# GpSimd, not VectorE, sums the logarithms between chunk middles in the recurrent heads

## The chip, the cores and the metric

One Trainium2 chip runs the program on 8 cores at once. Every core computes one sample of the batch, so the cores do the same work on other data and exchange nothing. The metric is the device time of the slowest core in microseconds. The time before is the median of three runs.

## What is computed

The reference is a two-layer block on 2048 latent tokens and a prefix of 256 context tokens, width 1024. Layer 0 mixes differential softmax attention with four bidirectional recurrent heads (HGRN2); layer 1 is a chunked gating and convolution layer. The change lies in the recurrent heads:

```
def step(S, inp):                       # one chunk of 64 tokens
    qb, kb, vb, gb = inp                # gb = log of the forget gate
    G = jnp.cumsum(gb, axis=2)
    diff = G[:, :, :, None, :] - G[:, :, None, :, :]
    decay = jnp.exp(jnp.where(mask, diff, -jnp.inf))
    A = jnp.einsum('bhtk,bhsk,bhtsk->bhts', qb, kb, decay)
    o = einsum('bhts,bhsv->bhtv', A, vb) + einsum('bhtk,bhkv->bhtv', qb * exp(G), S)
    S_new = exp(G_last)[..., None] * S + einsum('bhsk,bhsv->bhkv', kb * exp(G_last - G), vb)
```

The scan runs forward and backward, over 36 chunks (4 of context and 32 latent), for 4 heads with keys and values of width 128.

## The kernel before

Each core runs stages one after the other: the projections, the attention, the recurrent heads, and then the tail (output projection, second layer). Every engine has its own instruction stream, written out by hand, and the engines are joined by semaphores.

In the recurrent heads a **pair** `a` (0 to 19) is a head `h = a // 5` and a position `p = a % 5`: a block of tokens for the forward direction and one for the backward direction. A block has 512 tokens (8 chunks), or 256 (4 chunks, the context) at `p = 0`. Exponentials are taken relative to the middle of each chunk (element 31 of 64), and the state is carried from chunk middle to chunk middle, so a factor `m` between neighbouring middles is needed for every chunk. Its logarithm, `marg`, is the sum of what is left of the chunk before (G at 63 less G at 31) and G at 31 of this chunk. For the backward direction it takes two more small operations through `lall`.

Every engine walks through **steps** `s`; `HGRN_STEP` is the order of the kinds of work in a step. The kinds `f`, `q`, `lf` and `scan` treat pair `s`; `mid`, `E` and `qg` treat pair `s-1`; `T`, `A` and `U0`/`U1` treat pair `s-2`; `O`, `SS` and `fin` are outputs of a finished block, in two of five steps. In a step:

- TensorE: `f` (gate projection, L769), `T` (transposes, L786), `ada` (L843), `U0` (L816), `q` (L777), `A` (L796), `O` (L829, L835), `U1`, `SS` (L855).
- ScalarE: copy of the transposes (L881), `f` (three functions, L892, L896, L900), `E` (exponential of `marg` into `m`, L918; then for each direction L924, the positive exponential `Ep`, and L925, the negative one `Em`), `O` (square, L941), `q` (L932), `lf` (logarithm of the gate, L907), `SS` (L947, L949).
- VectorE: `mid` (L981 to L992), `ada` (L1038), `U0` (state updates, L1020), `A` (masking, L1001), `qg` (q times exponential, two of 128x512, L1033), `scan` (cumulative sums, L1051 and L1053), `U1` (L1020), `fin` (L1058).
- GpSimd: `mid` (loads of weights where they are due, then the subtraction of the chunk middle from G, twice, L1094), `ada` (the issue of a weight load, L129), `E` (the key product `kg`, twice, L1102), `U0` and `U1` (products of states with `m`, `Smid`, twice each, L1120), `fin` (L1108).

The semaphores around the change: `G` counts scans. `mid1`, `mid2` and `marg` order the small operations among themselves, and `marg` also releases L1094 on GpSimd and L918 on ScalarE. `sub` (from L1094) releases `Ep` and `Em` and the next scan; `Ep` releases `qg`, `Em` releases `kg`; `lf` releases the scan. ScalarE does `lf` of pair `s` only behind `E` of pair `s-1`.

Of the kernel before, what the change touches and what calls it, by code (L numbers as in the profile page):

```python
# [125 lines left out]
def load_later(k, n):  # L126
    l, c = ADA_LATER[n // 2]
    lo = c * 512 + (n % 2) * 256
    k.pool.dma_start(out=k.wa2[n % 2], in_=k.adaw_d[l].rearrange("(k p) n -> p k n", p=128)[:, :, lo:lo + 256]).then_inc(k.s["wa2%d" % (n % 2)], 16)  # L129
# [438 lines left out]
def pair_blocks(p):  # L568

    return (p, (5 - p) % 5)  # L570


def block_tokens(b):
    return (0, 256) if b == 0 else (CTX + (b - 1) * 512, 512)


def group_chunks(g, d):

    if d == 0:
        return [4 * g + j for j in range(4)]  # L580
    return [3 - j for j in range(4)] if g == 0 else [39 - 4 * g - j for j in range(4)]


def pair_groups(p):
# [9 lines left out]
HGRN_STEP = {  # L594
    "pe": (("v", 0), ("gate", 0), ("f", 0), ("T", 0), ("ada", 0), ("U0", 0), ("q", 0), ("A", 0), ("mods", 0), ("O", 0), ("U1", 0), ("SS", 0)),
    "act": (("v", 0), ("gate", 0), ("T", 0), ("f", 0), ("E", 0), ("mods", 0), ("O", 0), ("q", 0), ("lf", 0), ("SS", 0)),
    "dve": (("mid", 0), ("ada", 0), ("U0", 0), ("A", 0), ("qg", 0), ("scan", 0), ("U1", 0), ("fin", 0)),
    "pool": (("mid", 0), ("ada", 0), ("E", 0), ("U0", 0), ("U1", 0), ("fin", 0)),
}

# [45 lines left out]
def hgrn_order(engine):  # L646

    for t in V_ORDER[:V_FIRST]:
        yield "v", 0, t
    for n in range(GATES_FIRST):  # L650
        yield "gate", n // 4, n % 4 + 1
    for s in range(N_PAIRS + 6):
        if engine == "dve" and N_PAIRS + 2 <= s < N_PAIRS + 4:
            for c in range(3):
                yield "wo", 3 * (s - N_PAIRS - 2) + c, 0
        for name, late in HGRN_STEP[engine]:
            yield from step_events(name, s - late)
    if engine == "dve":
        for c in (6, 7):
            yield "wo", c, 0  # L660
# [40 lines left out]
def hgrn_uses(bk):  # L701

    us = HgrnUses(bk)
    for what, a, i in hgrn_order("pe"):
        us.step(what, a, i)
    return us
# [7 lines left out]
def load_wB(k, h):  # L714
    k.pool.dma_start(out=k.wB[h % 2], in_=k.ewB_d[h].rearrange("p (g k c) -> p g k c", g=3, k=8)).then_inc(k.s["wB%d" % (h % 2)], 16)
# [236 lines left out]
def dve_hgrn(k):  # L952
    dve, w, s = k.dve, k.w["dve"], k.s
# [13 lines left out]
    for what, a, i in hgrn_order("dve"):  # L967
        h, p, par = a // 5, a % 5, a % 2
        nt = 256 if p == 0 else 512
        nch = nt // 64  # L970
        G3 = [k.G[d][:, 0:nt].rearrange("p (c l) -> p c l", l=64) for d in range(2)]
        if what == "mid":
            bf, bb = pair_blocks(p)
            cf, cb = block_tokens(bf)[0] // 64, block_tokens(bb)[0] // 64
            lfb = k.lf[par][1][:, 1:1 + nt].rearrange("p (c l) -> p c l", l=64)
            marg = k.marg[par]
# [5 lines left out]
            dve.tensor_copy(out=k.lstb[1][:, cb:cb + nch].unsqueeze(2), in_=G3[1][:, :, 31:32])
            if p == 0:
                dve.tensor_copy(out=k.lstb[1][:, 36:37].unsqueeze(2), in_=G3[1][:, 0:1, 31:32])
            dve.tensor_tensor(out=k.lall[:, 0:nch].unsqueeze(2), in0=G3[1][:, :, 63:64], in1=lfb[:, :, 63:64], op=ALU.add).then_inc(s["mid1"], 1)
            w.wait_ge(s["mid1"], a + 1)
            lo = 0 if p else 1
            dve.tensor_tensor(out=marg[:, 0, lo:nch].unsqueeze(2), in0=G3[0][:, lo:nch, 31:32], in1=k.lstb[0][:, cf + lo - 1:cf + nch - 1].unsqueeze(2), op=ALU.add)
            dve.tensor_tensor(out=k.lall[:, 8:8 + nch].unsqueeze(2), in0=k.lall[:, 0:nch].unsqueeze(2), in1=G3[1][:, :, 31:32], op=ALU.subtract).then_inc(s["mid2"], 1)
            w.wait_ge(s["mid2"], a + 1)  # L990
            hi = nch if p else 3
            dve.tensor_tensor(out=marg[:, 1, 0:hi], in0=k.lall[:, 8:8 + hi], in1=k.lstb[1][:, cb + 1:cb + 1 + hi], op=ALU.add).then_inc(s["marg"], 1)  # L992
        elif what == "A":
            for d in range(2):
                u = of["A", a, d]
                b = pair_blocks(p)[d]
# [1 line left out]
                if h >= 1:  # L998
# [3 lines left out]
                                  in1=k.tri[:, d, :].unsqueeze(1).to_broadcast([128, 4, 128]), op=ALU.mult).then_inc(s["free%d" % u.bank], 1)  # L1002
        elif what == "U":
# [3 lines left out]
            for n in range(4):  # L1007
                for d in range(2):
# [3 lines left out]
                    c = group_chunks(i, d)[n]  # L1012
# [52 lines left out]
def pool_hgrn(k):  # L1065
    pool, w, s = k.pool, k.w["pool"], k.s
    us = hgrn_uses(k.bk["pool"])
    of = us.of
    for n in range(2):
        load_later(k, n)  # L1070
    pool.memset(k.epsB, EPS)
    pool.memset(k.onesM, 1.0)
    pool.memset(k.oneB, 1.0).then_inc(s["oneB"], 1)
    for par in range(2):
        z = pool.memset(k.lf[par][1][:, 0:1], 0.0)
    z.then_inc(s["lf_zero"], 1)
    for what, a, i in hgrn_order("pool"):
        h, p, par = a // 5, a % 5, a % 2
        nt = 256 if p == 0 else 512
        nch = nt // 64  # L1080
        if what == "mid":
            if p == 0 and 1 <= h < 3:
                for d in range(2):
                    u = of["f", a - 1, d]
                    w.wait_ge(s["full%d" % u.bank], u.full)
                load_wB(k, h + 1)
            if a == N_PAIRS - 1:
                w.wait_ge(s["sg"], 2 * N_PAIRS)
                load_wC(k)
            w.wait_ge(s["marg"], a + 1)  # L1090
            for d in range(2):
                G3 = k.G[d][:, 0:nt].rearrange("p (c l) -> p c l", l=64)
                out = k.lf[par][d][:, 1:1 + nt].rearrange("p (c l) -> p c l", l=64)
                pool.tensor_tensor(out=out, in0=G3, in1=G3[:, :, 31:32].to_broadcast([128, nch, 64]), op=ALU.subtract).then_inc(s["sub"], 1)  # L1094
        elif what == "E":
            if a >= 1:
                for u in [of["T", a - 1]] + ([of["A", a - 1, 0], of["A", a - 1, 1]] if (a - 1) % 5 else []):
                    w.wait_ge(s["full%d" % u.bank], u.full)
            for d in range(2):
                w.wait_ge(s["lf"], 2 * a + d + 1)  # L1100
                w.wait_ge(s["Em"], 2 * a + d + 1)
                pool.tensor_tensor(out=k.kg[d][:, 0:nt], in0=k.sig[par][d][:, 0:nt], in1=k.lf[par][d][:, 1:1 + nt], op=ALU.mult).then_inc(s["kg"], 1)  # L1102
        elif what == "fin":
            u, n = of["O", a, i], of["n", a, i]
            y, ug = k.yT[:, 4 + a, (i - 1) * 512:i * 512], of["gate", a, i]
            w.wait_ge(s["free%d" % ug.bank], ug.after)
            w.wait_ge(s["free%d" % u.bank], u.after)
            pool.tensor_tensor(out=y, in0=k.osq[n % 2], in1=y, op=ALU.mult).then_inc(s["fin"], 1)  # L1108
        elif what == "ada" and a + 2 < len(ADA_STEPS):
            u = of["ada", a]  # L1110
            w.wait_ge(s["full%d" % u.bank], u.full)
            load_later(k, a + 2)
        elif what == "U" and i >= 1:
            for d in range(2):
                c0 = min(group_chunks(i, d))
                w.wait_ge(s["S%d" % d], 35 * h + 4 * i + 3)
                if h >= 1:
                    uo = of["O", h - 1, (c0 - 4) // 8 + 1]
                    w.wait_ge(s["full%d" % uo.bank], uo.full)
                pool.tensor_tensor(out=k.Smid[d][:, c0 - 4:c0, :], in0=k.Vin[d][:, c0 % 8:c0 % 8 + 4, :], in1=k.m[d][:, c0:c0 + 4].unsqueeze(2).to_broadcast([128, 4, 128]), op=ALU.mult).then_inc(s["Smid%d" % d], 1)  # L1120
# [31 lines left out]
def load_wC(k):  # L1152
    k.pool.dma_start(out=k.wC, in_=k.owC_d.rearrange("p (g k c) -> p g k c", g=3, k=8)).then_inc(k.s["wC"], 16)
# [680 lines left out]
```

## Time and profile before

| | before |
|---|---|
| time, median of 3 runs | 1196.9 us (1196.49 to 1197.29) |
| profiled execution, span of the slowest core (core 7) | 1192.8 us |
| spans of the 8 cores | 1186.7 to 1192.8 us |
| TensorE / VectorE / ScalarE / GpSimd busy | 84% / 58% / 57% / 42% |
| the recurrent steps on core 7, first scan to last scan | 519.3 to 794.3 us |
| end of the last output of the recurrent heads | 835.6 us |

How to read it: the profile is of one execution, on the slowest core; its times run from that core's first instruction. The time of a run is some 4 us longer than the span. An average over the whole span says little here, since the stages have different limits; the stretch from about 520 to 836 us is the one that holds the change. A duration of an instruction includes the time that it stands still once started.

### The profile page before, as it was taken

The page shows a single profiled execution, that of the slowest core. Times are in us where ns is not written, and L with a number is a line of the kernel's source. Part 1 is how long each engine was busy: PE and PEld are TensorE (multiplying, and loading weights), DVE is VectorE, ACT ScalarE, POOL GpSimd, SP SyncE. Part 2 cuts the span into 40 slices and gives each one's busy share as a digit, 9 for nine tenths or more (in the row PEclk, how much of TensorE's full clock was granted, in tenths as well). Part 3 has the DMA queues.
Part 4 walks back from the last instruction along what each step waited for, and adds up shares of the span by engine and source line. Part 5 has one row for each costly group of instructions (what it writes and reads, how often), then busy time and mean ns, then how long its engine had stood idle before and what let it go on. Part 6 is the DMA issues. An engine that isn't in the chain of part 4 may idle for free.

```text
span 1192.8 us, 21809 instructions; the slowest of 8 cores (1186.7 to 1192.8 us)
## 1 busy us (share of the span) xinstructions
PE 1004.8 (84%) x7453; PEld 529.0 (44%) x7453; DVE 688.1 (58%) x1500; ACT 684.5 (57%) x985; POOL 504.4 (42%) x475
## 2 busy tenths in 40 slices
PE   1589999999999999998785765734799997899998
PEld 0244554555565556444343343422344443344443
DVE  3359896244334433225979989896476664255343
ACT  1056666999999999368777585852234443222200
POOL 2279995111111111124857766685345453123100
PEclk9899999999999999998798796966799998899999
DMA  9971210400000000244241411157933324420168
GB/s 206 156 161 54 72 36 1 72 2 1 2 16 2 2 2 2 54 54 54 37 63 19 63 19 19 20 109 169 236 102 106 110 90 106 71 71 19 71 212 281
DMA packets 44797, 87.64 MB, mean 73 GB/s; under 512 B 4848, under 2 KB 29584, under 8 KB 43536
## 3 DMA queue, kind: packets, MB, share of 16 engines
q0 software_dynamic: 26544, 29.36, 17.0%
q1 hardware_dynamic: 18144, 56.89, 15.3%
q8 instruction: 60, 0.98, 0.3%
q14 instruction: 49, 0.40, 0.1%
HBM read 98.81 MB, written 16.79 MB: 97 GB/s over the span
## 4 chain that ended last, share of the span: by engine, by line
PE 63%; DVE 14%; issue 9%; DMA 5%; ACT 5%; POOL 3%; DVEq 1%; another core or an unknown queue 0%; ACTq 0%; POOLq 0%; SPq 0%
PE psum L477 13%; PE psum L1414 9%; PE psum L441 8%; PE psum L1249 6%; PE psum L1423 5%; DMA arena<-ada_w 3%; PE psum L777 3%; PE psum L749 2%; PE psum L285 2%; PE psum L288 2%; PE psum L758 2%; DVE arena L1020 2%; DMA arena<-x 2%; PE psum L299 2%; PE psum L293 2%
## 5 line engine op out<-in xcount | busy, mean ns | idle before, releaser
L492 ACT ACTIVATE arena<-psum 128x1024 bf16<-128x1024 f32 x288 | 266.2, 1108 | 7.9 <-PE psum L477 7.9
L477 PE MATMUL psum<-arena 128*128 128x129 bf16 x2304 | 184.1, 222 | 8.2 <-DVE arena L510 6.0
L477 PEld LDWEIGHTS psum<-arena 128*128 128x128 bf16 x2304 | 131.7, 98 | 77.0 <-issue 62.0
L441 PE MATMUL psum<-arena 64*128 64x512 bf16 x576 | 112.5, 388 | 2.0 <-DVE arena L364 1.2
L1414 PE MATMUL psum<-arena 128*128 128x512 bf16 x512 | 112.9, 384 | 0.0
L548 POOL TENSOR_TENSOR arena<-arena 128x4 f32<-128x4 f32 x16 | 16.1, 1008 | 218.4 <-DVE arena L532 218.4
L1120 POOL TENSOR_TENSOR arena<-arena 128x512 bf16<-128x512 f32 x64 | 87.4, 1385 | 29.4 <-DVE arena L1020 29.4
L1249 PE MATMUL psum<-arena 128*128 128x512 bf16 x384 | 87.9, 386 | 0.0
L1414 PEld LDWEIGHTS psum<-arena 128*128 128x128 bf16 x512 | 50.6, 99 | 61.8 <-issue 2.8
L1020 DVE SCALAR_TENSOR_TENSOR arena<-arena,psum 128x128 f32<-128x128 f32 x272 | 73.3, 339 | 7.9 <-PE psum L816 4.5
L816 PE MATMUL psum<-arena 64*128 64x128 bf16 x288 | 18.0, 256 | 69.2 <-DVE arena L1020 59.0
L769 PE MATMUL psum<-arena 128*128 128x512 bf16 (+1 forms) x320 | 72.6, 386 | 1.4 <-ACTq L109 1.4
L1222 PE MATMUL psum<-arena 128*128 128x512 bf16 x256 | 61.4, 396 | 4.8 <-POOL arena L1108 4.8
L1509 POOL TENSOR_TENSOR arena<-arena 128x512 bf16<-128x512 f32 x16 | 26.1, 1629 | 92.8 <-DVE arena L1481 92.8
L390 POOL TENSOR_TENSOR arena<-arena 128x1024 bf16<-128x1024 f32 x18 | 42.4, 2356 | 39.3 <-DVE arena L340 39.1
L1102 POOL TENSOR_TENSOR arena<-arena 128x512 bf16<-128x512 f32 (+1 forms) x40 | 48.2, 1218 | 25.4 <-ACT arena L925 16.9
L510 DVE COPY arena<-psum 128x390 f32<-128x390 f32 (+1 forms) x48 | 21.9, 512 | 63.2 <-PE psum L477 63.2
L538 DVE COPY arena<-psum 128x512 bf16<-128x512 bf16 x16 | 6.8, 425 | 89.1 <-PE psum L452 89.1
L1249 PEld LDWEIGHTS psum<-arena 128*128 128x128 bf16 x384 | 37.6, 99 | 43.3 <-issue 3.1
L1283 ACT ACTIVATE arena<-arena 128x1024 bf16<-128x1024 f32 x16 | 16.9, 1058 | 68.0 <-DVE arena L1321 68.0
L1423 PE MATMUL psum<-arena 128*128 128x512 bf16 x256 | 55.4, 379 | 0.0
L402 POOL TENSOR_TENSOR arena<-arena 128x16 f32<-128x16 f32 (+1 forms) x18 | 50.0, 2775 | 12.6 <-DVE arena L357 12.6
(189 smaller groups left out, 1987.7 us busy)
## 6 DMA issues: line engine op xcount, KB each, us to landing
arena<-x SPq DMA_DIRECT2D x32, 512.0 KB, 4.6
out<-arena SPq DMA_DIRECT2D x32, 512.0 KB, 5.2
arena<-ada_w POOLq DMA_DIRECT2D x16, 512.0 KB, 5.8
arena<-out SPq DMA_DIRECT2D x16, 512.0 KB, 5.7
arena<-ada_w POOLq DMA_DIRECT2D x4, 1024.0 KB, 31.7
arena<-even_w_A POOLq DMA_DIRECT2D x4, 1024.0 KB, 57.6
arena<-even_w_out SPq DMA_DIRECT2D x8, 512.0 KB, 6.5
arena<-odd_w_D POOLq DMA_DIRECT2D x4, 1024.0 KB, 13.2
```

The source lines that it names most:

```text
L402: pool.tensor_tensor(out=k.qrs[t % 2][:, lo:16], in0=k.qss[t % 2][:, lo:16], in1=k.mh[:, lo:16], op=ALU.pow).then_inc(s["qrs"], 1)
L441: mm = pe.matmul(k.bank(3 + 2 * (g % 2) + m), lhsT=k.qkT[rows, 4 + b // 4, j * 128:(j + 1) * 128], rhs=k.qkT[rows, b // 4, q0:q0 + 512], s ...
L477: mm = pe.matmul(acc_of(k, m, t)[:, 0:129], lhsT=k.Et[g % 3][:, m * 512 + t * 128:m * 512 + (t + 1) * 128], rhs=k.vaug[:, j, b // 4, 0:129 ...
L492: e = act.activation(out=k.Et[g % 3], in_=k.psum[:, 3 + 2 * (g % 2):5 + 2 * (g % 2), :].rearrange("p b n -> p (b n)"), func=AF.Exp)
L769: mm = pe.matmul(k.bank(u.bank)[:, 0:nt], lhsT=k.wB[h % 2][:, 1 + d, c, :], rhs=k.hT[:, c, t0:t0 + nt], start=(c == 0), stop=(c == 7))
L1020: dve.scalar_tensor_tensor(out=k.Vin[d][:, cn % 8, :], in0=k.Vin[d][:, c % 8, :], scalar=k.m[d][:, c:c + 1], in1=pu, op0=ALU.mult, op1=ALU ...
L1102: pool.tensor_tensor(out=k.kg[d][:, 0:nt], in0=k.sig[par][d][:, 0:nt], in1=k.lf[par][d][:, 1:1 + nt], op=ALU.mult).then_inc(s["kg"], 1)
L1120: pool.tensor_tensor(out=k.Smid[d][:, c0 - 4:c0, :], in0=k.Vin[d][:, c0 % 8:c0 % 8 + 4, :], in1=k.m[d][:, c0:c0 + 4].unsqueeze(2).to_broad ...
L1222: mm = pe.matmul(k.bank(u.bank), lhsT=k.yT[:, c, t * 128:(t + 1) * 128], rhs=k.o_wo[c][:, n * 512:(n + 1) * 512], start=(c == 0), stop=(c ...
L1249: mm = pe.matmul(k.bank(u.bank), lhsT=k.h1[:, c, i * 128:(i + 1) * 128], rhs=k.wC[:, g, c, :], start=(c == 0), stop=(c == 7))
L1414: mm = pe.matmul(k.bank(u.bank), lhsT=k.wD[j][:, g, c, :], rhs=k.h1[:, c, b * 512:(b + 1) * 512], start=(c == 0), stop=(c == 7))
L1423: mm = pe.matmul(k.bank(u.bank), lhsT=k.yT[:, c, i * 128:(i + 1) * 128], rhs=k.o_wo[c][:, n * 512:(n + 1) * 512], start=(c == 0), stop=(c ...
```

## The change

The seven small operations of `mid` (six where `p > 0`) leave VectorE. GpSimd does them, with the same operands, the same waits and the same semaphores, behind its weight loads and directly ahead of its own subtraction. `mid` disappears from VectorE's order in `HGRN_STEP`.

```diff
-    "dve": (("mid", 0), ("ada", 0), ("U0", 0), ("A", 0), ("qg", 0), ("scan", 0), ("U1", 0), ("fin", 0)),
+    "dve": (("ada", 0), ("U0", 0), ("A", 0), ("qg", 0), ("scan", 0), ("U1", 0), ("fin", 0)),
...
-        if what == "mid":
-            w.wait_ge(s["G"], 2 * (a + 1))
-            w.wait_ge(s["m"], 2 * (a - 1))
-            if a:
-                w.wait_ge(s["marg"], a)
-            dve.tensor_tensor(out=k.lstb[0][:, cf:cf + nch].unsqueeze(2), in0=G3[0][:, :, 63:64], in1=G3[0][:, :, 31:32], op=ALU.subtract)
...
+            w.wait_ge(s["G"], 2 * (a + 1))
+            w.wait_ge(s["m"], 2 * (a - 1))
+            if a:
+                w.wait_ge(s["marg"], a)
+            pool.tensor_tensor(out=k.lstb[0][:, cf:cf + nch].unsqueeze(2), in0=G3[0][:, :, 63:64], in1=G3[0][:, :, 31:32], op=ALU.subtract)
+            pool.tensor_copy(out=k.lstb[1][:, cb:cb + nch].unsqueeze(2), in_=G3[1][:, :, 31:32])
+            if p == 0:
+                pool.tensor_copy(out=k.lstb[1][:, 36:37].unsqueeze(2), in_=G3[1][:, 0:1, 31:32])
+            pool.tensor_tensor(out=k.lall[:, 0:nch].unsqueeze(2), in0=G3[1][:, :, 63:64], in1=lfb[:, :, 63:64], op=ALU.add).then_inc(s["mid1"], 1)
+            w.wait_ge(s["mid1"], a + 1)
+            lo = 0 if p else 1
+            pool.tensor_tensor(out=marg[:, 0, lo:nch].unsqueeze(2), in0=G3[0][:, lo:nch, 31:32], in1=k.lstb[0][:, cf + lo - 1:cf + nch - 1].unsqueeze(2), op=ALU.add)
+            pool.tensor_tensor(out=k.lall[:, 8:8 + nch].unsqueeze(2), in0=k.lall[:, 0:nch].unsqueeze(2), in1=G3[1][:, :, 31:32], op=ALU.subtract).then_inc(s["mid2"], 1)
+            w.wait_ge(s["mid2"], a + 1)
+            hi = nch if p else 3
+            pool.tensor_tensor(out=marg[:, 1, 0:hi], in0=k.lall[:, 8:8 + hi], in1=k.lstb[1][:, cb + 1:cb + 1 + hi], op=ALU.add).then_inc(s["marg"], 1)
             w.wait_ge(s["marg"], a + 1)
```

## Rows read from the trace of the kernel before

**Rows 1.** The page: the span, and section 1, busy time of each engine.
```profile
span 1192.8 us, 21809 instructions; the slowest of 8 cores (1186.7 to 1192.8 us)
...
PE 1004.8 (84%) x7453; PEld 529.0 (44%) x7453; DVE 688.1 (58%) x1500; ACT 684.5 (57%) x985; POOL 504.4 (42%) x475
```

**Rows 2.** Busy time by stretches of 50 us: PE, PEld, DVE, ACT, POOL.
```profile
750.00:800.00 50.00, 29.04 (x270) 17.02 (x268) 46.12 (x99) 34.41 (x64) 36.67 (x30) 0.80 0.22 52
```

**Rows 3.** Groups by line on VectorE, 440 to 930 us: busy us, mean ns.
```profile
L985 DVE TENSOR_TENSOR arena<-arena 128x8 f32<-128x8 f32 x16 | 15.3, 955 | 0.0
```

**Rows 4.** Who waited for the last small operation, L992: us in total, times.
```profile
  POOL arena L1094: 24.7, 20
  ACT arena L918: 20.3, 9
```

**Rows 5.** Timeline of VectorE around pair 9: start us, us, engine, line, operation.
```profile
656.34 1.01 DVE L985 TENSOR_TENSOR arena<-arena 128x8 f32<-128x8 f32 x1
657.46 0.17 DVE L988 TENSOR_TENSOR arena<-arena 128x8 f32<-128x8 f32 x1
...
661.50 5.25 DVE L1033 TENSOR_TENSOR arena<-arena 128x512 bf16<-128x512 f32 x2
666.85 0.69 DVE L1051 TENSOR_TENSOR_SCAN arena<-arena 128x256 f32<-128x256 f32 x1
```

**Rows 6.** Timeline of GpSimd around pair 9.
```profile
655.27 2.05 POOL L1120 TENSOR_TENSOR arena<-arena 128x512 bf16<-128x512 f32 x2 [2.50 <-DVE arena L1020]
658.12 2.07 POOL L1094 TENSOR_TENSOR arena<-arena 128x512 f32<-128x512 f32 x2 [0.80 <-DVE arena L992]
660.14 0.94 POOL L129 DMA_DIRECT2D arena<-ada_w  x1
661.11 2.49 POOL L1102 TENSOR_TENSOR arena<-arena 128x512 bf16<-128x512 f32 x2
663.56 2.03 POOL L1120 TENSOR_TENSOR arena<-arena 128x512 bf16<-128x512 f32 x2
```

**Rows 7.** Timeline of ScalarE around pair 9.
```profile
658.18 0.35 ACT L918 ACTIVATE arena<-arena 128x8 f32<-128x8 f32 x2 [4.06 <-DVE arena L992]
...
661.56 1.08 ACT L907 ACTIVATE arena<-arena 128x256 f32<-128x256 f32 x2
```

**Rows 8.** Groups by line and shape on GpSimd: busy us, mean ns.
```profile
L1094 POOL TENSOR_TENSOR arena<-arena 128x512 f32<-128x512 f32 x32 | 33.2, 1057 | 18.1 <-DVE arena L992 18.1
...
L396 POOL TENSOR_TENSOR arena<-arena 128x1 f32<-128x1 f32 x18 | 9.8, 547 | 2.7
...
L1094 POOL TENSOR_TENSOR arena<-arena 128x256 f32<-128x256 f32 x8 | 4.8, 614 | 6.6 <-DVE arena L992 6.6
...
L394 POOL TENSOR_SCALAR arena<-arena 128x1 f32<-128x1 f32 x18 | 3.4, 190 | 8.2 <-ACT arena L234 6.9
```

**Rows 9.** Timeline of GpSimd in the tail: an operation that waits for the one before.
```profile
870.40 0.19 POOL L1366 TENSOR_SCALAR arena<-arena 128x1 f32<-128x1 f32 x1 [3.09 <-ACT arena L1283]
870.74 0.55 POOL L1368 TENSOR_TENSOR arena<-arena 128x1 f32<-128x1 f32 x1
```

**Rows 10.** Timeline of VectorE, pair 11.
```profile
688.45 3.03 DVE L1033 TENSOR_TENSOR arena<-arena 128x512 bf16<-128x512 f32 x1 [0.27 <-ACT arena L924]
692.96 1.23 DVE L1051 TENSOR_TENSOR_SCAN arena<-arena 128x512 f32<-128x512 f32 x1 [1.48 <-ACT arena L907]
```

**Rows 11.** Timeline of GpSimd, pair 11.
```profile
688.41 2.51 POOL L1102 TENSOR_TENSOR arena<-arena 128x512 bf16<-128x512 f32 x2
```

**Rows 12.** Timeline of ScalarE: the exponential of `marg` in pair 3, pair 7.
```profile
573.39 0.30 ACT L918 ACTIVATE arena<-arena 128x8 f32<-128x8 f32 x2
...
629.04 0.31 ACT L918 ACTIVATE arena<-arena 128x8 f32<-128x8 f32 x2
```

**Rows 13.** Timeline of ScalarE, pair 11: the second square.
```profile
690.44 0.60 ACT L941 ACTIVATE arena<-psum 128x512 f32<-128x512 f32 x1 [0.31 <-PE psum L835]
```

**Rows 14.** The chain that ended last, pair 19.
```profile
798.54 1.06 POOL arena L1094
```

More of the change, by code:

```diff
@@ L970, in dve_hgrn @@
         nch = nt // 64
-        G3 = [k.G[d][:, 0:nt].rearrange("p (c l) -> p c l", l=64) for d in range(2)]
-        if what == "mid":
[L973 to L976, printed above, removed]
-            w.wait_ge(s["G"], 2 * (a + 1))
-            w.wait_ge(s["m"], 2 * (a - 1))
-            if a:
-                w.wait_ge(s["marg"], a)
-            dve.tensor_tensor(out=k.lstb[0][:, cf:cf + nch].unsqueeze(2), in0=G3[0][:, :, 63:64], in1=G3[0][:, :, 31:32], op=ALU.subtract)
[L982 to L993, printed above, removed]
+        if what == "A":
             for d in range(2):
@@ L1089, in pool_hgrn @@
                 load_wC(k)
+            G3 = [k.G[d][:, 0:nt].rearrange("p (c l) -> p c l", l=64) for d in range(2)]
+            bf, bb = pair_blocks(p)
+            cf, cb = block_tokens(bf)[0] // 64, block_tokens(bb)[0] // 64
+            lfb = k.lf[par][1][:, 1:1 + nt].rearrange("p (c l) -> p c l", l=64)
+            marg = k.marg[par]
+            w.wait_ge(s["G"], 2 * (a + 1))
[14 more added lines that the diff above has]
+            pool.tensor_tensor(out=marg[:, 1, 0:hi], in0=k.lall[:, 8:8 + hi], in1=k.lstb[1][:, cb + 1:cb + 1 + hi], op=ALU.add).then_inc(s["marg"], 1)
             w.wait_ge(s["marg"], a + 1)
```

## The prediction

> **What bounds the kernel now.** I read the page first for the span of the slowest core and the engines' shares, 58% VectorE and 42% GpSimd [rows 1]. Averages decide nothing, so the busy time by stretches came next: in 750 to 800 us VectorE is busy 46.1 of 50 us and GpSimd 36.7 [rows 2]. VectorE looks like the bound there, and taking work from it looks right. Third, the groups by line show that this busy time is partly standing still. L985, an operation on 8 columns, takes 955 ns on average [rows 3], while L988 beside it needs 0.17 us [rows 5]. The timelines explain it: L985 of pair 9 starts at 656.34 and ends at 657.35; GpSimd's two L1120 end at 657.32 [rows 5, 6]. A VectorE operation with both inputs in SBUF stands until GpSimd's running operation is done. So `mid`, from 655.83 to 657.98, ends no earlier than GpSimd is free anyway.
>
> The Trainium skill (SBUF — State Buffer, section "SBUF: two separate sides") states it as an exclusive lock of a shared port pair that is held for a whole instruction, the loser blocking fully. That agrees with L985's 1.01 us.
>
> Fourth, the list of who waited for L992: GpSimd's L1094 in all 20 pairs, ScalarE's L918 in 9 [rows 4]. The loop of a step is scan, U1 on VectorE, `Smid` on GpSimd, `mid`, subtraction, `E` and `lf` on ScalarE, next scan. `mid` lies in this loop, and the question is by how much it gets longer or shorter there, not how busy VectorE is.
>
> **Part 1: time taken off VectorE.** Six or seven operations leave, some 2.2 us per pair (655.83 to 657.98 in pair 9). VectorE can then begin U0 that much earlier, as its inputs are there. But behind U0 and A comes `qg`, which needs `Ep`, and behind that the scan, which needs `lf`; both hang on the subtraction. The relief pays only where VectorE itself is late at the scan. In pair 11 it isn't: the scan waits 1.48 us for L907 [rows 10]. In pairs 4, 8, 9, 13, 14 and 18 it is: in pair 9 `lf` is done at 662.15 (first half of the 1.08 us from 661.56 [rows 7]) and the scan starts at 666.85 [rows 5].
>
> **Part 2: the price on GpSimd.** The trace before has no small addition on GpSimd. L1094 takes 1057 ns at 512 columns and 614 at 256 [rows 8]: 1.73 ns a column and 171 ns fixed, so 185 ns at 8 columns. A one-input operation on one column takes 190 [rows 8]. I take 0.2 us. The upper bound is L396, a power with two inputs, 547 ns on one column; its slope (about 0.16 us a column, from 1.0 us for four in the attention's groups) leaves some 0.4 us fixed. An operation that waits for the one before starts 0.15 us after its end (870.59 to 870.74 [rows 9]); there are three such hand-overs (`mid1`, `mid2`, `marg`). So D, from GpSimd free to subtraction, is 6 x 0.2 + 3 x 0.15 = 1.65 us; lower bound 6 x 0.17 + 0.3 = 1.3, upper 6 x 0.4 + 0.45 = 2.85.
>
> **Part 3: the delay of the subtraction.** Now it starts 0.2 to 0.8 us after GpSimd is free: 657.32 to 658.12 in pair 9, 0.80 [rows 6]. Its new start is GpSimd free plus D: 0.85 us later in pair 9, 1.1 where the gap is 0.5 (pairs 8, 13, 18), 1.3 to 1.4 where it is 0.2 (10, 19). Queued behind `mid` on GpSimd are the subtraction, the load issue L129 (a weight that is due a step later), `kg` and `Smid`; `kg` releases T on TensorE. The weight loads ahead of `mid` keep their place, so no transfer into wB or wC is moved.
>
> **Part 4: what each pair passes on.** After a subtraction at t, `Ep` ends at t+1.8 and t+2.9, `Em` at t+2.4 and t+3.5 and the first `lf` at t+4.25 (t+4.0 at 256 columns; 658.12 to 662.15 in pair 9 [rows 6, 7]); a scan that waits for it starts at t+4.45 or t+4.2.
> - Pairs 0 to 3 and 5: ScalarE comes to L918 2.5 us or more after the subtraction has begun (573.39 in pair 3 [rows 12], the subtraction at 570.83). Hidden: 0.
> - Pairs 6, 10, 11, 15, 16: ScalarE has squares and copies between `E` and `lf` that wait for TensorE; in pair 11 the second square waits 0.31 us [rows 13], the first 0.57. That hides 0.5 to 0.9 of 1 to 1.4 us. Left: 0.3 each, 1.5 together. Without that cover it would be 5.
> - Pairs 7, 12, 17: L918 starts 1.4 us behind the subtraction (629.04 in pair 7 [rows 12] against 627.68), and squares follow. Left: 0.1 each, 0.3, but see part 5 for pair 7.
> - Pairs 4, 8, 14, 18, where VectorE is late: new scan against old is (delay) + 4.45 or 4.2 less the old distance from subtraction to scan. 4: -0.75. 8: 645.42 + 4.45 against 650.07, -0.2. 14: -0.65. 18: +0.5. Together -1.1.
> - Pair 19: the subtraction at 798.54 is in the chain that ended last [rows 14]; of its 1.4 us, 1.3 goes through. What follows (outputs, the tail's x and weight loads) moves with it.
>
> **Part 5: the late `qg`.** In pair 9 VectorE's two L1033 take 5.25 us, of which 4.65 is the first one standing, while GpSimd runs two L1102 and two L1120 without a gap from 661.11 to 665.59 [rows 5, 6]. In pair 11 the second L1033 starts 0.04 us behind the first L1102 (688.45 against 688.41) and takes 3.03 until both are done [rows 10, 11]. A GpSimd run without gaps keeps VectorE out for all of it. It comes about when L129 delays `kg` until both `Em` are there: in pairs 6, 9, 11, 13. In the new order the first `qg` runs behind the second subtraction, but `Ep` (t+2.9) and L129's end (t+3.0) still leave the second `qg` those 0.04 us late in 9 and 13. It ends with the run: pair 9 at 658.97 + 3.0 + 4 x 1.04 + 0.55 = 666.7, the scan at 666.8: -0.05. Pair 13: +0.25. Pair 7, now just outside this pattern (there the second `Em` ends only 0.3 us before the first L1102), falls into it: the run ends at 635.7, the scan starts at 636.35 against 634.28: +2.1.
>
> Sum: 0 + 1.5 + 0.3 - 1.1 + 1.3 - 0.05 + 0.25 + 2.1 = 4.3 us on the span of 1192.8. The median lies 4.1 us above that span; with the same distance 1196.9 + 4.3 = 1201.2.
>
> **The rivals.**
> (a) Relief wins, faster. If the second `qg` gets in ahead of `kg` in pairs 9 and 13, their scans start at t+4.2 and t+4.45: 658.97 + 4.2 = 663.2 against 666.85 in pair 9, -3.7, and -3.2 in pair 13; pair 7 loses nothing. 4.3 - 3.65 - 3.45 - 2.1 = -4.9: 1192. For it: what decides is 0.04 us. Against: pairs 6 and 11 already have the new pattern (first `qg` early, second locked out).
> (b) Small operations cost twice, slower by more. At 0.33 us each D is 2.45 us and 0.8 more goes through in about 15 pairs, where covers are used up: +12 on top, 1213; at 0.4, 1219. For it: L396; against it the fixed 171 ns of L1094.
> The Trainium skill (GPSIMD Engine Reference, section "Engine selection") has two-input elementwise work about twice as slow on GpSimd as on VectorE; by that rule, applied to VectorE's undisturbed 0.17 us, this rival would be what happens.
> (c) Covers are enough, no change. If pair 7 stays outside the pattern and the TensorE-bound pairs pass on nothing, 4.3 - 2.1 - 1.5 = 0.7: 1197.6.
>
> **How the numbers follow.** What a measurement of this kernel can tell from no change is 0.2%, 2.4 us (1194.5 to 1199.3). Forecast 1201.2, own range 1198 to 1206: chance 0.45, of which 0.12 lies within the bound. (a) 0.2, (b) 0.2, (c) 0.15. Faster 0.2, same 0.12 + 0.15 = 0.27, slower 0.33 + 0.2 = 0.53. The range leaves out the far half of (a)'s side and what of (b) lies above 1213: 1192.5 to 1213.
>
> **What would show it.** Groups: the small operations on GpSimd near 200 ns; GpSimd busy up by some 25 us, VectorE's down by 40 or more. The subtraction 1.6 us after GpSimd is free in every pair. L1033 of over 2 us as the second of pairs 6, 7, 9, 11 and 13, not as the first. First to last scan longer by 3 us. I am wrong if the small operations take 0.35 us or more, if no L1033 stands in pair 9, or if VectorE's scans still come late with nothing holding them.

## The result and the profile after

The changed kernel takes 1199.15 us against 1196.51 us, medians of 12 runs each; the ratio is 1.0019, 95% interval 1.001 to 1.0028. By the ratio that is 2.3 us slower (1.2 to 3.4). The forecast was 4.3 us, and the prediction had put what can't be told from no change at 2.4 us, so the size lies just inside that bound, while the interval leaves zero out. Two of the changed kernel's 12 executions ran in a slower state of the chip (1229 and 1261 us); all ratios and intervals in this document are of the other executions alone.

The page of the profile after: the span and section 1, busy time by engine. It is of core 5, the slowest this time.

```profile
span 1196.5 us, 21808 instructions; the slowest of 8 cores (1187.2 to 1196.5 us)
## 1 busy us (share of the span) xinstructions
PE 1009.6 (84%) x7453; PEld 530.6 (44%) x7453; DVE 647.4 (54%) x1376; ACT 684.2 (57%) x985; POOL 519.4 (43%) x599
```

Against [rows 1] VectorE is busy 41 us less and has 124 instructions fewer; GpSimd has 124 more and is busy 15 us more. So the change does what it says. The prediction had expected some 25 us more on GpSimd: on core 7 the small operations do take 25.0 us in all, but GpSimd's state products (L1120 before, L1119 after) stand less, 82.1 us instead of 87.4. All that follows is of core 7, the core of the rows before. First its busy time by stretches (PE, PEld, DVE, ACT, POOL):

```profile
700.00:750.00 50.00, 31.02 (x289) 18.04 (x285) 40.09 (x82) 32.84 (x64) 39.29 (x59) 0.80 0.09 12
750.00:800.00 50.00, 30.72 (x262) 16.68 (x260) 36.94 (x69) 33.98 (x62) 35.51 (x45) 0.78 0.21 54
```

In 750 to 800 us VectorE was busy 46.1 us [rows 2] and is busy 36.9 now. It is no longer near its limit, and yet the kernel is no faster.

The groups on GpSimd by line and shape, 500 to 830 us (busy us, mean ns, idle before). L1093 is the subtraction, L1094 before; L1077 to L1088 are the small operations:

```profile
L1093 POOL TENSOR_TENSOR arena<-arena 128x512 f32<-128x512 f32 x32 | 33.2, 1057 | 2.3
...
L1077 POOL TENSOR_TENSOR arena<-arena 128x8 f32<-128x8 f32 x16 | 3.4, 215 | 5.8 <-DVE arena L1031 5.8
L1081 POOL TENSOR_TENSOR arena<-arena 128x8 f32<-128x8 f32 x16 | 3.4, 209 | 0.0
...
L1088 POOL TENSOR_TENSOR arena<-arena 128x8 f32<-128x8 f32 x16 | 3.2, 200 | 2.6 <-POOL arena L1085 0.4
```

The small addition that no row of before showed takes 200 to 215 ns, beside an estimate of 200. The idle time before the subtraction fell from 18.1 [rows 8] to 2.3 us: GpSimd now fills that time, and more, with the small operations.

The timeline of GpSimd around pair 9 (start us, us, engine, line, operation):

```profile
657.42 2.04 POOL L1119 TENSOR_TENSOR arena<-arena 128x512 bf16<-128x512 f32 x2 [0.58 <-DVE arena L998]
659.42 0.21 POOL L1077 TENSOR_TENSOR arena<-arena 128x8 f32<-128x8 f32 x1
...
660.88 0.20 POOL L1088 TENSOR_TENSOR arena<-arena 128x8 f32<-128x8 f32 x1 [0.43 <-POOL arena L1085]
661.22 2.07 POOL L1093 TENSOR_TENSOR arena<-arena 128x512 f32<-128x512 f32 x2
663.24 0.94 POOL L129 DMA_DIRECT2D arena<-ada_w  x1
664.20 2.49 POOL L1101 TENSOR_TENSOR arena<-arena 128x512 bf16<-128x512 f32 x2
666.66 2.03 POOL L1119 TENSOR_TENSOR arena<-arena 128x512 bf16<-128x512 f32 x2
```

GpSimd is free at 659.46 and the subtraction begins at 661.22, 1.76 us later (this pair and pair 13; 1.48 in most others), where it was 0.80 [rows 6]. The same stretch on VectorE (L998 is U1 and U0, L1020 before; L979 is A; L1011 is `qg`, L1033 before):

```profile
655.92 2.12 DVE L998 SCALAR_TENSOR_TENSOR arena<-arena,psum 128x128 f32<-128x128 f32 x8
657.97 0.15 DVE L1016 TENSOR_TENSOR arena<-psum,arena 128x2 f32<-128x2 f32 x1
659.15 1.90 DVE L998 SCALAR_TENSOR_TENSOR arena<-arena,psum 128x128 f32<-128x128 f32 x7 [1.03 <-PE psum L816]
...
661.53 1.28 DVE L979 TENSOR_TENSOR arena<-psum,arena 128x512 bf16<-128x512 f32 x2
663.10 0.74 DVE L1011 TENSOR_TENSOR arena<-arena 128x512 bf16<-128x512 f32 x1 [0.29 <-ACT arena L924]
```

Two things are to be seen. Between U1 and U0 VectorE now waits 1.03 us for TensorE's L816. And the first `qg`, which took 4.65 of the 5.25 us in [rows 5], now takes 0.74; the second one stands instead, from 664.24 to 669.25, behind the GpSimd run that begins at 664.20. The groups on VectorE, 540 to 830 us, first before, then after, show where its free time went:

```profile
L1020 DVE SCALAR_TENSOR_TENSOR arena<-arena,psum 128x128 f32<-128x128 f32 x272 | 73.3, 339 | 7.9 <-PE psum L816 4.5 <-issue 1.7 <-ACT arena L918 0.5
L1033 DVE TENSOR_TENSOR arena<-arena 128x512 bf16<-128x512 f32 x32 | 46.2, 1471 | 5.2 <-ACT arena L924 5.2
```

```profile
L998 DVE SCALAR_TENSOR_TENSOR arena<-arena,psum 128x128 f32<-128x128 f32 x272 | 73.6, 338 | 20.9 <-PE psum L816 19.0 <-POOL arena L1119 1.4 <-issue 0.2
L1011 DVE TENSOR_TENSOR arena<-arena 128x512 bf16<-128x512 f32 x32 | 49.2, 1539 | 21.6 <-ACT arena L924 21.4
```

Waiting ahead of U0 and U1 rose by 13.0 us and ahead of `qg` by 16.4 us. That is most of the some 41 us that VectorE was relieved of.

The length of the recurrent stage, from the start of the first scan to the end of the last output, tells the change apart from what differs ahead of it. It is read from the starts of the scans on all 8 cores: 315.0 us before, 318.4 after (means), so +3.4 us. The 8 cores of one profile scatter around their mean by some 1 to 1.6 us (2.4 in e3 below), so such a difference is good to about 0.5 us. By pair (distance from one scan to the next, after less before, mean of 8 cores; 19 is from the last scan to the end of the last output):

```
pair      0..2    3     4     5     6     7     8     9    10    11    12    13    14    15    16    17    18    19
after     +0.4  +3.0  -2.6  -0.2  +0.3  +1.5  -1.5  +0.2  -0.4  +0.3  -0.7  +1.0  -0.8  +0.9  +0.8  -0.1  +0.6  +0.7
```

### The profile page after: what moved, and what is told of

Its sections match the earlier page's. It is cut to its first block, busy times and chain, and to the rows that moved or that the text cites. A ratio compares the mean times of both kernels' runs of the same rounds, so it can differ in the third digit from the quotient of the medians.

```text
span 1196.5 us, 21808 instructions; the slowest of 8 cores (1187.2 to 1196.5 us)
## 1 busy us (share of the span) xinstructions
PE 1009.6 (84%) x7453; PEld 530.6 (44%) x7453; DVE 647.4 (54%) x1376; ACT 684.2 (57%) x985; POOL 519.4 (43%) x599
## 4 chain that ended last, share of the span: by engine, by line
PE 64%; DVE 12%; issue 7%; ACT 6%; POOL 6%; DMA 3%; another core or an unknown queue 0%; DVEq 0%; ACTq 0%; POOLq 0%
PE psum L477 13%; PE psum L1413 9%; PE psum L441 8%; PE psum L1248 7%; PE psum L1422 5%; DMA arena<-ada_w 3%; PE psum L777 3%; PE psum L749 2%; PE psum L288 2%; PE psum L285 2%; PE psum L758 2%; PE psum L299 2%; DVE arena L1352 2%; PE psum L293 2%; PE psum L769 2%
## 5 line engine op out<-in xcount | busy, mean ns | idle before, releaser
L1119 POOL TENSOR_TENSOR arena<-arena 128x512 bf16<-128x512 f32 x64 | 82.0, 1302 | 30.9 <-DVE arena L998 30.9
L998 DVE SCALAR_TENSOR_TENSOR arena<-arena,psum 128x128 f32<-128x128 f32 x272 | 73.7, 338 | 21.0 <-PE psum L816 18.9
L816 PE MATMUL psum<-arena 64*128 64x128 bf16 x288 | 18.0, 256 | 61.9 <-DVE arena L998 48.4
L1508 POOL TENSOR_TENSOR arena<-arena 128x512 bf16<-128x512 f32 x16 | 26.1, 1628 | 92.8 <-DVE arena L1480 92.8
L1011 DVE TENSOR_TENSOR arena<-arena 128x512 bf16<-128x512 f32 x32 | 49.3, 1540 | 21.3 <-ACT arena L924 21.2
L402 POOL TENSOR_TENSOR arena<-arena 128x16 f32<-128x16 f32 (+1 forms) x18 | 50.0, 2779 | 15.3 <-DVE arena L357 15.3
```

Source lines behind the costliest of these rows:

```text
L402: pool.tensor_tensor(out=k.qrs[t % 2][:, lo:16], in0=k.qss[t % 2][:, lo:16], in1=k.mh[:, lo:16], op=ALU.pow).then_inc(s["qrs"], 1)
L998: dve.scalar_tensor_tensor(out=k.Vin[d][:, cn % 8, :], in0=k.Vin[d][:, c % 8, :], scalar=k.m[d][:, c:c + 1], in1=pu, op0=ALU.mult, op1=ALU ...
L1011: dve.tensor_tensor(out=k.qg[h % 2][d][:, (b - 1) * 512:b * 512], in0=k.qf[:, (b - 1) * 512:b * 512], in1=k.G[d], op=ALU.mult).then_inc(s[ ...
```

## The experiments

Two quantities are read from each trace. The **path** is the time from the end of a pair's second scan to the start of its subtraction, mean of pairs 3 to 19 on 8 cores. **Standing** are q products (`qg`) of over 2 us. The **hand-over** is the part of the path from the moment that GpSimd is free to the start of the subtraction. The stage is again first scan to last output, as a difference to the kernel before. Each ratio is to the kernel before as it ran beside the run, 1193.15 to 1196.51 us.

```
run                          ratio   95% interval      path   stage   standing in pairs
before                                                 4.58     0     6 9 11 13
after                        1.0019  1.001  - 1.0028   5.43   +3.4    3 6 7 9 11 13 (3 on 7 cores, 7 on 6)
e4  after, gap               0.9965  0.9953 - 0.9977   5.40   -3.6    none
e5  before, gap              0.998   0.997  - 0.999    4.58   -2.7    none
e2  after, load issue late   1.0019  1.0009 - 1.0029   5.45   +2.8    none but pair 2, on 1 core
e3  after, five more         1.0102  1.0089 - 1.0115   6.26  +13.1    6 9 11 13 (3 on 3 cores, 7 on 6)
e9  after, two small         0.9939  0.9925 - 0.9952   4.37   -6.4    6 9 11 13
e6  GpSimd, early            0.9934  0.9919 - 0.995    4.46   -8.6    6 9 11 (13 on 6 cores)
e7  GpSimd, early, gap       0.9904  0.9889 - 0.9918   4.55  -11.6    none
e8  VectorE, early           1.0138  1.0122 - 1.0153   5.44  +14.9    3 6 7 9 11 13
e10 e6 with a delay          1.0     0.9991 - 1.0008   5.19   +1.0    6 9 11 13, 3 and 7 (on 7 cores)
e11 after, again             1.0015  1.0004 - 1.0026   5.43   +3.2    6 9 11 13, 3 and 7 (on 4 cores)
```

Theory A: the move trades a longer path for a relieved VectorE, and runs of GpSimd without a gap, which keep VectorE out, add to the loss. Theory B, its rival: every pair pays the longer hand-over, and a product that stands costs nothing, as it is made up for at once.

**A gap between the key products, in the changed kernel (e4) and in the kernel before (e5).** GpSimd's second key product waits for its first.

```diff
                 w.wait_ge(s["Em"], 2 * a + d + 1)
+                w.wait_ge(s["kg"], 2 * a + d)
                 pool.tensor_tensor(out=k.kg[d][:, 0:nt], in0=k.sig[par][d][:, 0:nt], in1=k.lf[par][d][:, 1:1 + nt], op=ALU.mult).then_inc(s["kg"], 1)
```

> The changed kernel with one more wait: GpSimd's second key product waits for its first, which opens a gap of some 0.15 us in GpSimd's run. Theory A (the loss is mostly VectorE's second q product standing behind a GpSimd run without gaps, in pairs 3, 7, 9 and 13, less what the scans get back by running alone): no q product over 2 us in any pair, pairs 3, 7, 9, 13 give back 1.9, 1.4, 2.5 and 2.5 us, 8 us in all, near 1191 us, clearly faster than before. Theory B (the loss is the longer hand-over from GpSimd free to subtraction, 1.48 instead of 0.2 to 0.8 us, in every pair; a product that stands is paid back at once): still 1198 to 1199 us, whatever happens to the q products.

> The kernel before with the same wait between the two key products. Theory A: the first q product of pairs 9 and 13 gets in behind the first key product and takes some 1.5 us instead of 4.65; the scans of these pairs start 2.5 us earlier and give 1.4 us of it back by sharing with the state products again: 2 us in all, near 1194.5 us. Theory B: no change, 1196.5 us.

Measured: 0.9965 and 0.998, that is -4.2 and -2.4 us against the kernel before, and 6.5 us less than the changed kernel. VectorE and GpSimd in pair 9 of e4:

```profile
660.50 1.81 DVE L1011 TENSOR_TENSOR arena<-arena 128x512 bf16<-128x512 f32 x1 [0.39 <-ACT arena L924]
662.41 1.57 DVE L1029 TENSOR_TENSOR_SCAN arena<-arena 128x256 f32<-128x256 f32 x1
663.91 1.46 DVE L1031 TENSOR_TENSOR_SCAN arena<-arena 128x256 f32<-128x256 f32 x1
```

```profile
660.46 2.97 POOL L1102 TENSOR_TENSOR arena<-arena 128x512 bf16<-128x512 f32 x2
663.40 2.81 POOL L1120 TENSOR_TENSOR arena<-arena 128x512 bf16<-128x512 f32 x2
```

The second q product again starts 0.04 us behind the key product (660.50 against 660.46), but it gets in between the two and takes 1.81 us instead of 5.01. So with the same order of arrival it is the gap that lets VectorE in. Theory A holds for the size of the gain (it expected 8 and 2 us in the two kernels). B's part is true too: pair 9 wins 3.4 us against the changed kernel, but pair 10 gives 1.7 of it back, and its scans now run beside L1120 and take 1.57 and 1.46 us where they took 0.69 and 0.67 alone. With the pair behind it, each pair of a standing product wins 1.1 us (3 and 4), 1.0 (7 and 8), 1.7 (9 and 10) and 2.4 (13 and 14). Without any standing product, the move itself is worth -3.6 + 2.7 = -0.9 us of the stage, little more than the scatter.

**The load issue behind the key products (e2).**

```diff
-    "pool": (("mid", 0), ("ada", 0), ("E", 0), ("U0", 0), ("U1", 0), ("fin", 0)),
+    "pool": (("mid", 0), ("E", 0), ("ada", 0), ("U0", 0), ("U1", 0), ("fin", 0)),
```

> The changed kernel with GpSimd's issue of the weight load (0.94 us, in 14 steps) behind the two key products instead of ahead of them. Theory A (this issue makes the key products run without a gap and so shuts VectorE out): no q product over 2 us, and as in the run with the wait between the key products some 7 us less than the changed kernel, near 1192 us; up to 3 us more if the state products behind the issue come late. Rival (the run without gaps comes about anyway): q products of over 2 us stay in pairs 9 and 13, 1199 us.

Measured: no product stands from pair 3 on, as A says. With the issue of 0.94 us ahead of them, both `Em` are done 0.73 us before the first key product of pairs 9 and 13 ends, and without it 0.28. But the time is that of the changed kernel, 1.0019, which A missed by some 4 us beyond its allowance. GpSimd behind pair 9's subtraction, and VectorE's scans:

```profile
666.22 0.94 POOL L129 DMA_DIRECT2D arena<-ada_w  x1
667.19 2.05 POOL L1119 TENSOR_TENSOR arena<-arena 128x512 bf16<-128x512 f32 x2
```

```profile
665.25 1.57 DVE L1029 TENSOR_TENSOR_SCAN arena<-arena 128x256 f32<-128x256 f32 x1
666.75 3.05 DVE L1031 TENSOR_TENSOR_SCAN arena<-arena 128x256 f32<-128x256 f32 x1
```

The state products start a microsecond later, both fall into the second scan, and this scan of 256 columns takes 3.05 us, where it takes 0.67 alone. Pair 9 wins 3.7 us against the changed kernel and pair 10 loses 3.4. The same happens in pairs 8 and 16, where the first scan of 512 columns takes 3.7 to 4.0 us on all 8 cores, and 1.2 alone. So the standing has moved from the q products to scans.

**A longer and a shorter hand-over (e3, e9).** Five more small operations into a spare tile (e3); or, in place of the whole block of six or seven with its waits, two small additions that don't depend on each other (e9). e9 leaves the real sums out, so its factors `m` are not those of the kernel, and only its times are read.

```diff
             pool.tensor_tensor(out=k.lstb[0][:, cf:cf + nch].unsqueeze(2), in0=G3[0][:, :, 63:64], in1=G3[0][:, :, 31:32], op=ALU.subtract)
+            for e in range(5):
+                pool.tensor_tensor(out=k.scr[:, 8 * e:8 * e + nch].unsqueeze(2), in0=G3[0][:, :, 63:64], in1=G3[0][:, :, 31:32], op=ALU.subtract)
```

```diff
-            pool.tensor_tensor(out=k.lstb[0][:, cf:cf + nch].unsqueeze(2), in0=G3[0][:, :, 63:64], in1=G3[0][:, :, 31:32], op=ALU.subtract)
...
-            pool.tensor_tensor(out=marg[:, 1, 0:hi], in0=k.lall[:, 8:8 + hi], in1=k.lstb[1][:, cb + 1:cb + 1 + hi], op=ALU.add).then_inc(s["marg"], 1)
+            lo, hi = (0, nch) if p else (1, 3)
+            pool.tensor_tensor(out=marg[:, 0, lo:nch].unsqueeze(2), in0=G3[0][:, lo:nch, 63:64], in1=G3[0][:, lo:nch, 63:64], op=ALU.add)
+            pool.tensor_tensor(out=marg[:, 1, 0:hi].unsqueeze(2), in0=G3[1][:, 0:hi, 63:64], in1=G3[1][:, 0:hi, 63:64], op=ALU.add).then_inc(s["marg"], 1)
```

> The changed kernel with five more small operations of the same kind on GpSimd (into a spare tile), behind the first small one: the hand-over from GpSimd free to subtraction goes from 1.48 to 2.3 or 2.4 us. Theory A (pairs 0 to 3 and 5 have cover, the pairs with copies and squares for some 0.5 us that is used up by now): 0.9 us is passed on in 12 to 14 of 20 pairs, 11 to 13 us, near 1211 us. Theory B (every pair passes it on): 0.9 x 20 = 18 us, 1217 us.

> The changed kernel with two of the six small operations and without the two waits between them (the factors between chunk middles are then wrong, the work behind them is the same): the hand-over goes from 1.48 to about 0.5 us. Theory A: 1.0 us less in the 8 or 9 pairs where nothing else covers it (6, 8, 9, 13, 14, 18, 19 and in part 4, 10, 11), with the standing q products of pairs 3, 7, 9 and 13 left as they are: 8 us less, near 1191 us. Theory B: 1.0 x 20, near 1180 us.

Measured: the hand-over from GpSimd free to subtraction is 2.33 us in e3 and 0.46 in e9, beside 1.48. The stage is 9.7 us longer for 0.85 and 9.8 us shorter for 1.02: 11.4 and 9.6 us per microsecond of hand-over. 20 pairs would give 20; some half of it is covered, as A says, and B falls. The sizes hold something else as well: e9 also ends the standing of products 3 and 7, which A had expected to stay and which is worth some 2 us (see e11), and in e3 product 3 stands on 3 cores instead of 7. TensorE's granted clock differs too: from 519 to 836 us it is 0.82 to 0.83 on the cores of the kernel before, 0.80 on those of e8, the slowest below, and 0.82 to 0.84 in e7, the fastest. No run tells what part of a microsecond's price is the clock.

**The small operations early, on GpSimd (e6, with the gap e7).** They go behind the scan of their own pair, ahead of U1's state products, where GpSimd stood idle 2.50 us [rows 6]. The body of `sm` is the block of small operations of the changed kernel, from the waits for `G`, `m` and `marg` to L1088, unchanged; `mid` keeps the loads and, behind a wait for `marg`, the subtraction.

```diff
-    "pool": (("mid", 0), ("ada", 0), ("E", 0), ("U0", 0), ("U1", 0), ("fin", 0)),
+    "pool": (("mid", 0), ("ada", 0), ("E", 0), ("U0", 0), ("sm", 0), ("U1", 0), ("fin", 0)),
...
-    if name in ("f", "lf", "scan", "q"):
+    if name in ("f", "lf", "scan", "q", "sm"):
...
+        elif what == "sm":
...
```

> The changed kernel with the small operations still on GpSimd, but directly behind the scan of their own pair, ahead of U1's state products, where GpSimd stood idle some 2.5 us for VectorE's U1. The subtraction then has none of them ahead of it. Theory A: the hand-over from GpSimd free to subtraction falls from 1.48 to nearly 0, which at the measured 9.6 us per us of hand-over is 14 us less than the changed kernel if the idle time covers them fully, some 10 less if U1's products are pushed back a little: 1185 to 1189 us, with standing q products (over 2 us) left in pairs 6, 9, 11 and 13. Rival: the idle time is no cover, since GpSimd now waits for the scan with its state products behind it: within 2 us of the changed kernel.

> The same with the wait between the two key products. Theory A: the standing q products of pairs 9 and 13 go too, 4 to 6 us less than without the wait: 1181 to 1184 us. Rival (a product that stands is paid back): no difference to the run without the wait.

Measured: 0.9934 and 0.9904, 7.9 and 11.5 us faster than the kernel before, which took 1193.15 us beside them. e6 is as A expected. The gap brings 3.6 us more (3.0 of stage), a little less than the 4 to 6 expected. e7, at 1180.64 us, is the fastest kernel here. GpSimd in pair 9 of e6 (L1120 is the state product, L1072 the subtraction):

```profile
643.32 3.87 POOL L1120 TENSOR_TENSOR arena<-arena 128x512 bf16<-128x512 f32 x2
647.15 0.21 POOL L1083 TENSOR_TENSOR arena<-arena 128x8 f32<-128x8 f32 x1
...
648.32 0.20 POOL L1094 TENSOR_TENSOR arena<-arena 128x8 f32<-128x8 f32 x1
648.48 2.04 POOL L1120 TENSOR_TENSOR arena<-arena 128x512 bf16<-128x512 f32 x2
650.48 2.07 POOL L1072 TENSOR_TENSOR arena<-arena 128x512 f32<-128x512 f32 x2
```

The subtraction has nothing small ahead of it any more, but U1's products come 0.7 us later behind the scan than before: the early place isn't quite free. The path is 4.46 us, nearly that of the kernel before (4.58), with VectorE relieved. So the pair before and e6 measures the relief almost alone: -8.6 us, of which the 0.12 us of path are 1.3, leaves some 7 us. 6.1 of the 8.6 us come in pairs 4, 8, 9, 13, 14 and 18, those in which the prediction has VectorE late at the scan:

```
pair        4     8     9    13    14    18
e6       -1.8  -1.6  -0.3  -1.3  -0.4  -0.7
```

**Relief measured a second way (e10).** e6 with five small operations into a spare tile directly ahead of the subtraction.

```diff
+            for e in range(5):
+                g = k.G[0][:, 0:nt].rearrange("p (c l) -> p c l", l=64)
+                pool.tensor_tensor(out=k.scr[:, 8 * e:8 * e + nch].unsqueeze(2), in0=g[:, :, 63:64], in1=g[:, :, 31:32], op=ALU.subtract)
             w.wait_ge(s["marg"], a + 1)
```

> The run with the small operations early on GpSimd, with five small operations into a spare tile put in front of the subtraction: the hand-over from GpSimd free to subtraction is then again 0.8 to 0.9 us, as in the kernel before, while VectorE stays relieved and nothing else changes. It measures the relief of VectorE by itself. Theory A (relief is worth what the two runs with the wait between the key products say: the move changed the stage by -0.9 us there, of which some +7 is hand-over, so relief is 7 to 8 us): 0.9935 + 0.85 x 8 us gives back most of the gain, near 0.9985 of the kernel before, 1 to 4 us faster than it, as the lock-out of pairs 3 and 7 may come back. Theory B (relief is worth nothing where another engine is waited for): the same as the kernel before or slower, by up to 4 us.

Measured: 1.0, interval 0.9991 to 1.0008, so no gain where A had expected 1 to 4 us; by its expectation this is B's outcome. The hand-over is 0.80 us as intended, but what I had called equal isn't: the 0.7 us of U1's products remain, and the path is 5.19 us, 0.61 more than before. At some 11 us per microsecond that is 6.7; the stage is 1.0 longer, which leaves 5.7 for the relief, where e6 has 7. So the run roughly agrees with e6 when it is read by the path, a reading made after the result, and refutes the hand-over alone as the measure. The relief is not one number: by the same sum it is 6 us in the changed kernel (0.85 x 11 less 3.4) and 10 between e5 and e4, where no product stands (0.82 x 11 plus 0.9). It is in each case what is left over, at a price per microsecond that is itself rough; no run changes it by itself.

**Early on VectorE (e8).**

```diff
-    "dve": (("mid", 0), ("ada", 0), ("U0", 0), ("A", 0), ("qg", 0), ("scan", 0), ("U1", 0), ("fin", 0)),
+    "dve": (("ada", 0), ("U0", 0), ("A", 0), ("qg", 0), ("scan", 0), ("mid", -1), ("U1", 0), ("fin", 0)),
```

> The kernel before with the small operations still on VectorE, but directly behind the scan of their own pair, ahead of U1. Theory A: the hand-over falls from 0.8 to about 0.1 us, worth 0.7 x 9.6 = 6.7 us, and the small operations no longer stand; against it U1 and GpSimd's products behind it come 1.0 us later in the loop, at the same 9.6 us per us. In all 0 to 3 us slower than the kernel before, 1197 to 1199 us. Rival (VectorE's standing time inside the small operations, 24 us in all, is what counts): 10 us or more faster, 1186 us.

Measured: 1.0138, 16.5 us slower; both expectations missed. VectorE in pair 9:

```profile
656.50 1.99 DVE L1053 TENSOR_TENSOR_SCAN arena<-arena 128x512 f32<-128x512 f32 x1
658.67 0.69 DVE L981 TENSOR_TENSOR arena<-arena 128x8 f32<-128x8 f32 x1 [0.17 <-DVE arena L1053]
...
660.22 2.15 DVE L1020 SCALAR_TENSOR_TENSOR arena<-arena,psum 128x128 f32<-128x128 f32 x8
662.29 0.15 DVE L1038 TENSOR_TENSOR arena<-psum,arena 128x2 f32<-128x2 f32 x1
663.48 2.15 DVE L1020 SCALAR_TENSOR_TENSOR arena<-arena,psum 128x128 f32<-128x128 f32 x8 [1.03 <-PE psum L816]
```

U1 starts 1.73 us behind the scan's end instead of at once, not 1.0 as I had put in, and ahead of U0 there is the same wait of 1.03 us for TensorE as in the changed kernel. In the kernel before the small operations lay exactly in that wait. The path of 5.44 us explains 0.86 x 11 = 9.5 of the 14.9 us, and products stand in pairs 3 and 7 as well; what the rest is, above all the 2.6 us each in pairs 15 and 16, stays open.

**The changed kernel once more (e11)**, beside e10 on the same chip.

> The changed kernel itself once more, on the same chip as the run beside it. Every theory: 1.001 to 1.003 of the kernel before, the stage 3 us longer, standing q products in pairs 6, 9, 11 and 13 on every core and in 3 and 7 on most.

Measured: 1.0015 and +3.2 us of stage. Product 3 stands on 4 cores and product 7 on 4, beside 7 and 6 in the first profile; the stage is within 0.2 us of the first. The cores of one profile show what the two cost. Where product 3 stands, pair 3 lasts 17.6 us and pair 4 11.6, 29.2 together; on three of the four cores where it doesn't, 14.4 and 13.3, 27.7 together. For pairs 7 and 8 it is 15.0 and 14.0 against 13.1 and 15.3, again on three of the four. So a product that stands is paid back in part: 1.7 of 3.2 us in pair 4, 1.4 of 1.9 in pair 8.

## Why the prediction came out as it did

The direction and the range held; the size was 2.3 us where 4.3 were forecast, and several steps were wrong and partly cancelled. Of the stage's +3.4 us, pair 3 brings +3.0 that the sum had at nothing, and pairs 4 and 8 bring -4.1 where it had -0.95: that the total comes near is in part luck. Rival (c), no change at 1197.6, lies a little nearer to the result than the forecast.

- **What bounds** (right): VectorE's busy time was no bound. 41 us less of it, and the stage got longer. The path did decide.
- **Part 1, "VectorE can then begin U0 that much earlier, as its inputs are there"** (wrong). U0 waits for TensorE's L816, which is released by U1 itself. In pair 9 U0 starts 4.37 us behind the scan's end before (658.23 less 653.86) and 3.15 after (659.15 less 656.00): 1.2 us earlier, not 2.2. The small operations had covered a round trip of VectorE to TensorE. e8 shows the same wait. From 540 to 830 us the wait for L816 took back 14.5 of the some 41 us of relief (19.0 less 4.5). The last scan, U1 and U0 before, and the last scan after, in pair 9:

```profile
651.87 1.99 DVE L1053 TENSOR_TENSOR_SCAN arena<-arena 128x512 f32<-128x512 f32 x1
653.78 2.12 DVE L1020 SCALAR_TENSOR_TENSOR arena<-arena,psum 128x128 f32<-128x128 f32 x8
...
658.23 2.16 DVE L1020 SCALAR_TENSOR_TENSOR arena<-arena,psum 128x128 f32<-128x128 f32 x8 [0.15 <-issue]
```

```profile
654.01 1.99 DVE L1031 TENSOR_TENSOR_SCAN arena<-arena 128x512 f32<-128x512 f32 x1
```

- **Part 2** (right): 200 to 215 ns each, the hand-over 1.48 us in most pairs for a forecast of 1.65. The rule of the Trainium skill (GPSIMD Engine Reference, section "Engine selection"), about twice VectorE's time for two inputs, doesn't show at this size: 0.21 against 0.17 us.
- **Part 3** (right): the path grew by 0.85 us on average.
- **Part 4, pairs 0 to 3 and 5, "Hidden: 0"** (wrong for pair 3): +3.0 us, as its second q product stands 4.88 us:

```profile
577.25 4.88 DVE L1011 TENSOR_TENSOR arena<-arena 128x512 bf16<-128x512 f32 x1 [0.44 <-ACT arena L924]
582.23 1.23 DVE L1029 TENSOR_TENSOR_SCAN arena<-arena 128x512 f32<-128x512 f32 x1
```

  I had looked at ScalarE's cover only. GpSimd in the same pair:

```profile
575.24 1.83 POOL L129 DMA_DIRECT2D arena<-ada_w  x2
577.08 2.51 POOL L1101 TENSOR_TENSOR arena<-arena 128x512 bf16<-128x512 f32 x2
```

  The subtraction came later, two load issues (1.83 us together) follow it, and both `Em` were done 0.60 us before the first key product ended, where it was 0.29 in the kernel before.
- **Part 4, late pairs 4, 8, 14, 18, "together -1.1"** (too small): -4.3 us. Where no product stands, pair 4 gives 1.1 us and pair 8 mostly 0.5, near the -0.75 and -0.2 of the prediction. The rest, 1.7 and 1.4 us, comes with the product that stood: it let GpSimd's state products run ahead, so that the scans behind it ran alone, 2.34 us for both in pair 8 instead of 3.79. This term was missing altogether.
- **Part 4, TensorE-bound pairs, "1.5 together"**: +1.9, near. **Pair 19, 1.3**: 0.7.
- **Part 5** (the mechanism right): the second product of pairs 9 and 13 stands instead of the first, the scans move by +0.2 and +1.0 us for -0.05 and +0.25; pair 7 stands on 6 of 8 cores, and pairs 7, 12, 17 together are +0.7 us for 2.4. What I didn't see is that most of 7 is paid back in 8.
- **The SBUF rule** of the Trainium skill (SBUF — State Buffer, section "SBUF: two separate sides") has an operation of VectorE with two SBUF inputs and one of GpSimd that reads SBUF exclude each other for a whole instruction. It holds for `qg` and the small operations: `qg` of pair 9 stands 5.01 us, to the end of GpSimd's run. For the scans, which also have two SBUF inputs, it holds at times. In e2 the scan of 3.05 us stands while both L1119 run at full speed; but in most pairs both go on, more slowly, 1.99 us for a scan of 1.20 and 1.95 for an L1120 of 1.04, and there the measurement differs from the rule.
- **Rivals**: (a) did not come about, the 0.04 us stayed as they were; e4 shows that a gap of 0.14 us brings what (a) had hoped for. (b) falls with the 200 ns. (c) is nearest in its number, for another reason: covers were not enough (+1.9 us in the TensorE-bound pairs, +3.0 in pair 3), and the relief paid.

## What to carry to other kernels

Before work is taken off a busy engine, look at what it lay beside: here a third of the relief (14.5 of 41 us) became a wait for TensorE that the small operations had filled. Put small serial work where the receiving engine already waits for something else, not directly ahead of the operation that everybody waits for; a microsecond there cost about 10 us over 20 pairs, and the same move into the idle place turned +2.3 into -7.9 us. Where a gapless run of one engine keeps another's operation standing, as GpSimd's run does to `qg` here, a short wait in that run can be worth more than it costs: 0.14 us of gap brought 6.5 us in the changed kernel.

## What was not expected of the hardware

A VectorE product of two SBUF operands (128x512, 0.68 us alone) that starts while GpSimd's first key product runs either gets in behind it and takes at most 1.8 us, or stands through the whole run: up to four operations, 5.0 us, and 5.4 in e6. What decides is related to how long before the end of the first key product the second `Em` is done, for which the second key product waits: in the kernels without the added wait, no product stood at 0.36 us or less, and at 0.73 or more all did. In between both happen, and the limit isn't the same in every pair: in pair 3 a product stood from 0.39 us on and not at 0.36, in pair 7 one got in at 0.72 (e6) and others stood at 0.66 (e8), and in pair 17 of e2 products got in at 0.57. So a fixed limit is not shown, and what else decides stays open. A semaphore wait between the two key products, which leaves a gap of 0.14 us, ended the standing in all three kernels in which it was put (e4, e5, e7).

A scan is treated otherwise. In most cases a scan of 512 columns takes 2.0 us beside GpSimd's L1120 instead of 1.2, and L1120 1.95 instead of 1.04. But in pairs 8, 10 and 16 of e2, and in pair 16 of e10 on 7 cores and of the changed kernel on one, the two state products ran at their full speed and the scan stood for both, 3.0 to 4.0 us. What decides between the two was not tried.
